# Block 2: heads turned by VectorE in 32x32 blocks, in place of TensorE transposes

**Profile.** The page is one execution under the profiler, slowest core; times in us unless marked ns, Lnnn a source line. Parts: engine busy times, 40 slices in busy tenths (PEclk is TensorE's granted clock), DMA queues, the critical chain, the costliest instruction groups (busy, mean ns, idle before and its releaser), DMA issues.

```text
span 1800.3 us, 25383 instructions
## 1 busy us (share of the span) xinstructions
PE 1781.4 (99%) x9224; PEld 1488.8 (83%) x9224; DVE 760.9 (42%) x1340; ACT 1047.0 (58%) x1560; POOL 1360.7 (76%) x573
## 2 busy tenths in 40 slices
PE   7999999999999999999999999999999999999998
PEld 4888888888888888888888878898888888888887
DVE  2782344843334446343338374321112665431112
ACT  4645675445677654466665666555555566746554
POOL 5867787866778877676879766778888865688886
PEclk9999999999999999999999999999999999999999
DMA  9975556754556677455647544556665644456663
GB/s 368 313 232 164 164 176 210 237 154 136 158 180 188 175 208 232 137 152 150 194 135 223 152 130 140 175 172 191 188 190 175 190 143 133 146 179 196 187 186 129
DMA packets 171409, 327.88 MB, mean 182 GB/s; under 512 B 10416, under 2 KB 15792, under 8 KB 171312
## 3 DMA queue, kind: packets, MB, share of 16 engines
q1 hardware_dynamic: 168272, 320.49, 58.0%
q10 hardware_dynamic: 3040, 6.06, 1.0%
HBM read 325.46 MB, written 1.05 MB: 181 GB/s over the span
## 4 chain that ended last, share of the span: by engine, by line
PE 69%; POOL 15%; issue 14%; DMA 1%; ACT 0%; POOLq 0%; DVE 0%; SPq 0%; ACTq 0%; DVEq 0%
PE G L1892 16%; PE G L1894 16%; PE G L1893 16%; POOL wlo L525 15%; PE A L2601 3%; PE G L2601 2%; PE A L1892 2%; PE A L1894 2%; PE A L1893 2%; PE A L2602 1%; PE G L2602 1%; PE A L2344 1%; PE G L2366 1%; DMA raw<-in_w_in 1%; PE A L1946 1%
## 5 line engine op out<-in xcount | busy, mean ns | idle before, releaser
L525 POOL TENSOR_TENSOR wlo<-raw,whi 128x1024 fp32r<-128x1024 f32 (+1 forms) x568 | 1357.0, 2399 | 425.6 <-ACT whi L550 423.1
L550 ACT ACTIVATE whi<-raw 128x1024 fp32r<-128x1024 f32 (+1 forms) x568 | 593.4, 1048 | 570.3 <-PE G L1894 427.4
L1892 PE MATMUL G<-whi,hparts 128*128 128x512 f32 (+1 forms) x1472 | 581.9, 395 | 1.0 <-DVE hparts L1278 0.6
L1894 PE MATMUL G<-whi,hparts 128*128 128x512 f32 (+1 forms) x1472 | 568.1, 386 | 0.0
L1893 PE MATMUL G<-wlo,hparts 128*128 128x512 f32 (+1 forms) x1472 | 567.8, 386 | 0.0
L1892 PEld LDWEIGHTS G<-whi,hparts 128*128 128x128 f32 x1472 | 276.5, 188 | 59.1 <-issue 5.2
L1894 PEld LDWEIGHTS G<-whi,hparts 128*128 128x128 f32 x1472 | 276.3, 188 | 57.1
L1893 PEld LDWEIGHTS G<-wlo,hparts 128*128 128x128 f32 x1472 | 276.8, 188 | 50.8
L1892 PE MATMUL G<-whi,osplit 128*128 128x512 f32 x240 | 94.2, 393 | 0.0
L1894 PE MATMUL G<-whi,osplit 128*128 128x512 f32 x240 | 93.4, 389 | 0.0
L1893 PE MATMUL G<-wlo,osplit 128*128 128x512 f32 x240 | 93.4, 389 | 0.0
(11 more groups left out here) (413 smaller groups left out, 2554.4 us busy)
## 6 DMA issues: line engine op xcount, KB each, us to landing
raw<-in_w_in SPq DMA_DIRECT2D x324, 512.0 KB, 3.8
raw<-in_w_up SPq DMA_DIRECT2D x64, 512.0 KB, 3.7
raw<-in_w_down SPq DMA_DIRECT2D x64, 512.0 KB, 3.5
raw<-in_w_out SPq DMA_DIRECT2D x40, 512.0 KB, 3.9
raw<-in_w_branch_out SPq DMA_DIRECT2D x36, 512.0 KB, 4.4
modw<-in_w_mod SPq DMA_DIRECT2D x32, 512.0 KB, 5.0
raw<-in_w_branch SPq DMA_DIRECT2D x24, 512.0 KB, 3.5
modz<-in_w_mod SPq DMA_DIRECT2D x16, 512.0 KB, 9.8
```

The source lines that it names most:

```text
L525: pool.tensor_tensor(wlo[:, s, :, 0:n], raw[:, s, :, 0:n], whi[:, s, :, 0:n].bitcast(F32), ALU.subtract)\
L550: act.activation(whi[:, slot, :, 0:n], raw[:, slot, :, 0:n], ACT.Copy).then_inc(hi_ready, 1)
L1892: pe.matmul(bank, hi, whi[:, slot, kk, 0:n], start=first, stop=False)
L1894: return pe.matmul(bank, lo, whi[:, slot, kk, 0:n], start=False, stop=last)
```

**Starting point.**

- time, median of 3 runs: 1802.46 us (1802.33 to 1802.56)
- the profiled execution's time: 1802.23 us
- its span: 1800.3 us
- TensorE (PE) busy: 1781.4 us (99%)
- VectorE (DVE) busy: 760.9 us (42%)
- ScalarE (ACT) busy: 1047.0 us (58%)
- GpSimd (POOL) busy: 1360.7 us (76%)
- granted TensorE clock: 0.999

**Reference program.**

```python
h = _rmsnorm(x, g_mix)
qa, ka, va, qb, kb, vb, fl, qc, kc, vc, qi, ki, wi, gl = jnp.split(h @ w_in, COL_SPLITS, axis=-1)
br_a = _stick_breaking_attention(heads(qa, 8), heads(ka, 8), heads(va, 8))     # 8 heads of 64
log_f = jax.nn.log_sigmoid((fl + b_forget).astype(jnp.float32))
br_b = _forgetting_attention(heads(qb, 8), heads(kb, 8), heads(vb, 8), log_f)
qc, kc = _partial_rope(heads(qc, 8), positions), _partial_rope(heads(kc, 2), positions)
qi, ki = _partial_rope(heads(qi, 4), positions), _partial_rope(heads(ki, 1), positions)
br_c = _indexed_sparse_attention(qc, kc, vc, qi, ki, wi, top_k)                # top_k = 64
# each attention scores einsum(q, k) * 64 ** -0.5
```

**Modification.** The transposes of QA, KA, QB, KB and QC leave TensorE, and their copies leave ScalarE. VectorE turns each of the five in 16 instructions: one takes 32 partitions (tokens) and 32 features of each of four 128-wide blocks and two token tiles, 256 elements per partition, and turns it in blocks of 32x32. The index queries and the duplicated keys stay with TensorE. The factor 64 ** -0.5, before part of the copies, goes for QA and QB into the scale at the move out of PSUM (`rstd_q`), and for the third group into its keys (`dup`). The turns stand in VectorE's program before the forget gate's logarithm is used.

```diff
-        BESIDE = {(2, 1): (0,), (2, 2): (1,), (3, 0): (2,), (3, 1): (3,), (3, 2): (4,), (3, 3): (5,),
-                  (4, 0): (8, 9), (4, 1): (10, 11, 12), (4, 2): (6, 7)}
+        BESIDE = {(4, 0): (10, 11), (4, 1): (12,)}
...
                         act.activation(dst, A[turns["n"] % 4][:, 0:dst.shape[-1]], ACT.Copy,
-                                       scale=DH ** -0.5 if n // 2 in (0, 2, 4) else 1.0).then_inc(turned_copied, 1)
+                                       ).then_inc(turned_copied, 1)
...
+                act.wait_ge(query_scale, w(query_scale))
                 for c, col in enumerate(SECOND):
-                    evacuate((c + 1) % 2, [z2[:, t, col:col + CH] for t in range(TT)], ACT.Copy, scale,
+                    evacuate((c + 1) % 2, [z2[:, t, col:col + CH] for t in range(TT)], ACT.Copy,
+                             [rstd_q[:, t:t + 1] for t in range(TT)] if col in (QA, QB) else scale,
...
+            def turn_heads(dst, col):
+
+                for i in range(P // PART):
+                    for j in range(P // PART):
+                        rows, feats = slice(i * PART, (i + 1) * PART), slice(j * PART, (j + 1) * PART)
+                        ins = dve.transpose(dst[feats].rearrange("p h (t s) -> p t h s", t=TT)[:, :, :, rows],
+                                            z2[rows, :, col:col + W].rearrange("p t (h f) -> p t h f", f=P)[:, :, :, feats])
+                ins.then_inc(heads_turned, 1)
...
                 token_scale()
+                link(dve.tensor_scalar(rstd_q[:], rms[:, 0:TT], DH ** 0.5, None, ALU.mult))
+                dve.reciprocal(rstd_q[:], rstd_q[:]).then_inc(query_scale, 1)
...
-                        dve.tensor_copy(dup[:, t, 0:2, c * DH:(c + 1) * DH],
-                                        z2[:, t, KC:KC + 2 * DH].rearrange("p (g n) -> p g n", g=2))
+                        dve.tensor_scalar(dup[:, t, 0:2, c * DH:(c + 1) * DH],
+                                          z2[:, t, KC:KC + 2 * DH].rearrange("p (g n) -> p g n", g=2), DH ** -0.5, None, ALU.mult)
...
                 dve.wait_ge(dve_step, w(dve_step))
+                for a, col in ((0, QA), (1, KA), (4, QC), (2, QB), (3, KB)):
+                    if col != QC:
+                        dve.wait_ge(evacuated, w(evacuated, TT))
+                    turn_heads(t2[:, 4 * a:4 * a + 4], col)
                 dve.wait_ge(forget_log, w(forget_log))
...
-                pe.wait_ge(turned_copied, w(turned_copied, 4))
+                pe.wait_ge(turned_copied, w(turned_copied, 3))
...
-                pe.wait_ge(evacuated, w(evacuated, TT))
+                pe.wait_ge(evacuated, w(evacuated, 2 * TT))
+                pe.wait_ge(heads_turned, w(heads_turned, 5))
```

More of the change, by code:

```diff
@@ L276, in build @@
         rstd_sq = sb("rstd_sq", [P, TT])
+        rstd_q = sb("rstd_q", [P, TT])
         gate2 = [sb_at(f"gate2_{n}", [P, TT, CH], F32, at) for n, at in enumerate((
@@ L361, in build @@
         sm_normed, heads_out = sem("sm_normed"), sem("heads_out")
+        query_scale, heads_turned = sem("query_scale"), sem("heads_turned")
         last_rstd, out_scaled = sem("last_rstd"), sem("out_scaled")
@@ L1701, in layer @@
                 ins.then_inc(forget_ready, 1)
-                dve.wait_ge(evacuated, w(evacuated, 5 * TT))
+                dve.wait_ge(evacuated, w(evacuated, TT))
                 link(dve.tensor_scalar(wis[:], z2[:, :, WI:WI + NI], NI ** -0.5 * DH ** -0.5, None, ALU.mult))
@@ L2417, in turn_beside @@
                     for n in BESIDE.get((c, s), ()):
-                        if n == 8:
+                        if n == 10:
                             pe.wait_ge(roped, w(roped))
-                        if n in (4, 6):
-                            pe.wait_ge(evacuated, w(evacuated, TT))
                         m = turns["n"]
-                        if m >= 4:
-                            pe.wait_ge(turned_copied, w(turned_copied))
                         for b, blk in enumerate(blocks[2 * n:2 * n + 2]):
@@ L2432, in layer @@
                     p = (c + 1) % 2
-                    if c < 4:
-                        pe.wait_ge(evacuated, w(evacuated, TT))
+                    pe.wait_ge(evacuated, w(evacuated, TT))
                     for s in range(SLOTS):
```

**Outcome.** New time over old: 1.0146, so slower.

The changed kernel takes 1828.51 us, the median of four runs (1824.85 to 1833.15), against 1802.40 before (1802.33 to 1802.56): a ratio of 1.0146, 95% interval 1.0134 to 1.0159. It is 26 us slower, and its times spread over 8 us where those of before spread over 0.2.

A forecast was written before the change was run, and what follows sets the result against it. The prediction took TensorE as the limit where the change acts: 8.6 us of removed transposes less 3.6 us of stall waiting for VectorE's index sum gave a 5.0 us gain, 1797.5 us, with a range of 1793 to 1812.

The forecast's parts named there:

- The hole that was to take the turns: On VectorE in each layer: idle from 991.05 to 1018.31 us, with the added transposes done at 1018.3.
- the sign: Whole kernel: a gain of 5.0 us; chances 0.52 faster by over 0.2%, 0.19 within 0.2%, 0.29 slower.
- TensorE is the limit and its removed transposes lie on the path: On TensorE: 80 transposes removed over two layers at 0.108 us each, worth 8.6 us.
- VectorE's work costs only what reaches beyond its hole of 27 us: On VectorE, both layers: 27 us of added transposes cost time only where they outlast its idle stretch.
- One turn has a pitch of 0.34 us: On VectorE: each 256-element transpose priced like one of two additions, 0.34 us, 27 us in all for 80.
- VectorE is free from 991.05 us: On VectorE: free to start the transposes at 991.05 us, as in the profile before, and done at 1018.3.
- The sums behind the turns take 4.9 us: On VectorE after the transposes: forget and index work, 5.9 us before, counted as 4.9; index sum at 1023.2.
- TensorE asks at 1021.4: On TensorE: it needs the index sum at about 1021.4 us, against 1025.75 in the old order.
- the 1.8 forecast: TensorE's stall for the index sum: some 1.8 us in each layer, 3.6 in all.
- The stall costs its own length and nothing more: On TensorE: the sum took 8.6 us less 3.6 of stall, with no further term for the stall.
- The other side: VectorE transposes four-byte elements at half rate, 0.6 us each; TensorE stalls 22 to 23 us per layer: 1839 us.
- how steep the result is: Price of one VectorE transpose: each 0.01 us costs 1.6 us in two layers; at 0.37 the gain is gone.

**Why the prediction was wrong.**

The main cause of the measured outcome: VectorE needs 36 us in each layer for the 80 turns, they stand ahead of the forget and index sums in its program, and TensorE, which needs those sums for the scores, stands still for 16.8 us in each layer. The hole that was to take the turns was 27 us long, and VectorE came to it 6.8 us later than in the kernel before. With the same change and the same waits, but turns over all 128 partitions that took VectorE 6.65 us in place of 36, nothing stalled and the kernel took 1792.8 us, against 1828.5 with the change and 1802.3 without it (such turns leave the blocks in the wrong places, so they measure and don't repair). The rest of the change, alone, took 1802.6.

The prediction was 1797.5 us with a range up to 1812, so it had the sign wrong. Point by point:

- *TensorE is the limit and its removed transposes lie on the path; they are worth 8.6 us.* Right, and a little small: 9.5 us came back when nothing stalled (1802.3 less 1792.8).
- *VectorE's work costs only what reaches beyond its hole of 27 us.* Right as a mechanism. With 48 turns in place of 80 it ended near the edge of the hole: 2.1 us of stall over both layers in place of 33.6, and 1800.5 us.
- *One turn has a pitch of 0.34 us, as an addition of 256 elements has.* This step failed, and it is the larger of two. It is 0.45, and 80 x 0.11 us is 9 us of stall per layer. The row it was taken from is of two additions over 128 partitions that both read and write one and the same set of partitions, and they overlap; so do turns over 128 partitions, 0.33 us. The turns of the change read and write quarters of 32 partitions, between one and the next at least one of the two quarters changes, and none overlaps the one before it (0.436 us long at a pitch of 0.45, where those over 128 partitions are 0.402 long at 0.33). With 80 turns of 32 partitions that changed quarters only once in four, the pitch was 0.358 us and the kernel took 1816.7 us; with only the order of the sixteen changed, so that the quarter that is read changes in place of the one written, it stayed 0.45 (1826.8 us). This agrees with the Trainium skill, "VectorE: DVE Perf Modes", section "Two Vector instructions with no wait between them", by which an instruction is held until all earlier ones have finished when its input starts in another quadrant than the last read, or its output in another than the last written. The pitches measured here for turns of 256 elements fit that rule, with 0.12 us as this case's price of being held.
- *VectorE is free from 991.05 us.* The second failed step. In the changed kernel it came to the turns at 997.9: 6.8 us more. Copies ahead of the turns wait for GpSimd where the two overlap: a copy of 64 columns takes 0.18 us alone and took 2.39 while GpSimd subtracted. With the transposes gone GpSimd's gap at that place shrank from 1.39 to 0.83 us, and the copies fall into it in some layers and miss it in others. Kernels whose programs are the same up to the first layer's turns began them at 997.9, 997.7 and 997.7 us, and one at 992.9; that one stalled 11.8 us in its early layer and 16.8 in its late one. This step alone was enough to turn the sign: with the turns that changed quarters once in four, at 0.358 us each and so within 1.4 us of the forecast for all 80, the late start left stalls of 9.4 and 9.5 us, and 1816.7 us. The turns themselves never waited: 432 to 442 ns, with GpSimd busy or idle. The Trainium skill, "SBUF — State Buffer", section "SBUF: two separate sides", tells of a shared pair of ports that some of VectorE's instructions and those of GpSimd take for a whole instruction, while the other engine waits. The rows of the copies agree: 2.39 us is about the length of one of GpSimd's instructions (7.30 us for three).
- *The sums behind the turns take 4.9 us, and TensorE asks at 1021.4.* Near: 3.9 us (1033.91 to 1037.78) and 1021.2. Of the 15.0 us by which the stall of 16.8 exceeds the 1.8 forecast, 8.8 are the pitch and 6.8 the start; the shorter sums give 1.0 back, the earlier question adds 0.2, and 0.3 pass between the end of the sum and TensorE's start.
- *The stall costs its own length and nothing more.* A small term was missed, the clock, which the sum put at nothing: after a stall of 16.8 us TensorE's granted clock is 0.59 on the mean up to the next slab product, and that stretch takes 3.8 us in place of 2.3. So 33.6 us of stall, 3.1 of slow clock and 9.5 of gain give 27.2, and the spans differ by 27.5.
- *The other side: a turn at half the rate, 0.6 us, 1839 us.* The direction came true by another mechanism. The rate is not halved: 512 elements took 0.717 us and 256 took 0.450, so an element costs 1.04 ns and what grew is the 0.18 us beside them. The prediction had stated how steep the result is (1.6 us for each 0.01 us on a turn, so 18 us for 0.11), and yet held its range to a price below about 0.43 with the start as read.

The spread of the times, 8 us with the change and 0.2 before, fits the varying start, which the path sees only when VectorE is on it. Kernels in which VectorE wasn't on it spread by 0.2 to 0.6 us, all others by 3 to 8. That each slow execution was one with late starts was not shown.

**What to carry to other kernels.**

Work that is moved to an idle engine is free only as long as it fits into the hole. Take its price from a row with the same partitions as well as the same elements, multiply by the count, and if a hundredth of a microsecond on one instruction decides, widen the range accordingly. And when the engine that takes the work over also has instructions that wait for GpSimd, the start of the hole isn't fixed either.

**What the runs showed of the hardware that was not expected.**

- A turn of 128 partitions by 256 four-byte elements has a pitch of 0.33 us, and one of 32 partitions by 256 has 0.45 or 0.36, by whether its quarters change each time or once in four. The form with a quarter of the data is the slower.
- After a stall of 9.4 us TensorE's granted clock was 0.50, the lower of its two levels, 1.2 GHz, and it had been idle before it fell. It stayed there for the first 5.5 us of work after the stall of 9.4, and for some 3 us after the stall of 16.8. After a stall of 2.1 us it was 1.00 throughout. In the kernel whose turns change their quarters once in four:

```profile
1026.30:1030.50 4.20, 0.00 (x0) 0.03 (x1) 3.94 (x15) 0.00 (x0) 0.00 (x0) 0.52 0.43 125
1030.50:1034.40 3.90, 3.90 (x18) 3.15 (x20) 1.43 (x4) 0.00 (x0) 0.00 (x0) 0.50 0.00 0
1034.40:1036.00 1.60, 1.60 (x9) 1.19 (x6) 1.18 (x4) 1.35 (x2) 0.00 (x0) 0.50 0.00 0
1036.00:1038.00 2.00, 2.00 (x9) 1.64 (x8) 0.69 (x1) 1.24 (x2) 0.00 (x0) 0.83 0.00 0
```

So a shorter stall cost more in clock. TensorE's timeline shows it from the forget sum to the last of the 36 slab products behind it, first with turns over 128 partitions and no stall, then with the turns that change their quarters once in four:

```profile
1020.97 0.59 PE L2469 MATMUL A<-const,fgw 128*128 128x256 f32 x2
...
1031.29 0.39 PE L1911 MATMUL G<-whi,hparts 128*128 128x512 f32 x1
```

```profile
1030.50 1.19 PE L2470 MATMUL A<-const,fgw 128*128 128x256 f32 x2 [9.42 <-DVE work L1734]
...
1043.81 0.39 PE L1912 MATMUL G<-whi,hparts 128*128 128x512 f32 x1
```

That is 10.3 us with no stall and 13.3 after a stall of 9.4 (12.8 in the second layer); after the stalls of 16.8 in the changed kernel it is 11.9. It accounts for the time of that last kernel: 1792.7 without a stall, 18.9 of stall and 5.5 of slow clock give 1817.1, and the profiled execution took 1817.2. Why the clock came back later after the shorter stall stays open.
